# Two query tiles projected from tokens that are not yet normed, with an early reload of the tokens

### What is the reference?

```python
def layer(h, ...):
    m, ... = token_mixers(rmsnorm(h, norm1_w), ...)   # mix = [GLA | SSD];  out = mix @ w_out
    h = h + m
    h = h + peer(rmsnorm(h, norm2_w), peer_wq, peer_k1, peer_k2, peer_u, peer_v)

def rmsnorm(x, w):
    return x * lax.rsqrt(jnp.mean(x * x, axis=-1, keepdims=True) + EPS) * w

def peer(t, w_q, ...):
    q = (t @ w_q)               # 1024 -> 8 heads x 128: eight query tiles
    # scores against two sets of 128 keys, top 16, then 16384 experts: gelu(t . u) weighs v
```

### What does the change do?

The reload of the tokens goes into xn (free by then) in place of h, and is issued right after the first loads of the output weights, at the end of the input projections. GpSimd adds the GLA part in xn, and VectorE's add reads xn and writes h. Query tiles 28 and 29 are both projected from the tokens without norm factor, interleaved by k; tiles 30 to 35 keep the split form. ScalarE's split of tile 30 stands ahead of square 4 of the norm, the one of tile 31 behind all squares, and the one of tile 32 behind the evictions of both raw tiles, which themselves stand behind all eight copies xh.

```diff
+N_RAW = N_FEAT + KT
+N_SPLIT = N_RAW + 2
@@ sync engine (transfers)
             for j in range(4):
                 sp.wait_ge(proj_done, N_FEAT - 3 + j)
                 load_out(j, 0)
+            for k in range(KT):
+                sp.dma_start(xn[:, k, :], d["xT"][:, k, :]).then_inc(x_reloaded, 16)
...
-            sp.wait_ge(y_copied, TILES)
             sp.wait_ge(part_done, KT)
             load_out(3, 1)
-            for k in range(KT):
-                sp.dma_start(h[:, k, :], d["xT"][:, k, :]).then_inc(x_reloaded, 16)
@@ TensorE
-            def project_raw(n):
-
+            for n in range(N_RAW, N_SPLIT):
                 pe.wait_ge(ring_loaded[n % 4], 16 * (n // 4 + 1))
                 wait_proj_evacuated(pe, n)
-                for k in range(KT):
-                    pe.wait_ge(raw_ready, KT + k + 1)
+            for k in range(KT):
+                pe.wait_ge(raw_ready, KT + k + 1)
+                for n in range(N_RAW, N_SPLIT):
                     for x in range(2):
                         mm = pe.matmul(bank[2 * (n % 2) + x][:, 0:PHALF], ring[:, n % 4, k * P:(k + 1) * P],
                                        xn[:, k, META + x * PHALF:META + (x + 1) * PHALF], start=(k == 0), stop=(k == KT - 1))
-                    mm.then_inc(part_done if k < KT - 1 else proj_done, 1)
-
-            project_raw(N_FEAT + KT)
+                    if k == KT - 1:
+                        mm.then_inc(proj_done, 1)
+                    elif n == N_SPLIT - 1:
+                        mm.then_inc(part_done, 1)
...
-            for n in range(N_FEAT + KT + 1, N_PROJ):
-                pe.wait_ge(qlo_ready, n - N_FEAT - KT)
+            for n in range(N_SPLIT, N_PROJ):
+                pe.wait_ge(qlo_ready, n - N_SPLIT + 1)
                 wait_proj_evacuated(pe, n)
@@ ScalarE
             def weighted(k):
                 if k == 4:
                     act.wait_ge(x_added, KT)
-                    split_q(N_FEAT + KT + 1)
-                if k == 6:
-                    split_q(N_FEAT + KT + 2)
+                    split_q(N_SPLIT)
                 act.wait_ge(proj_dve, k + 1)
...
-            split_q(N_FEAT + KT + 3)
+            split_q(N_SPLIT + 1)
             for k in range(KT):
                 act.wait_ge(normed, norm_base[2] + k + 1)
                 act.activation(xh[:, k, :], xn[:, k, META:T], ACT.Copy).then_inc(xh_ready, 1)
-                if k == 4:
-                    from_pair(N_FEAT + KT, qh[:, 0, :], half=PHALF)
+            for n in range(N_RAW, N_SPLIT):
+                from_pair(n, qh[:, n - N_RAW, :], half=PHALF)
+            split_q(N_SPLIT + 2)
@@ VectorE
-                dve.tensor_tensor(h[:, k, :], h[:, k, :], part(k), ALU.add).then_inc(proj_dve, 1)
+                dve.tensor_tensor(h[:, k, :], xn[:, k, :], part(k), ALU.add).then_inc(proj_dve, 1)
...
-                    dve.wait_ge(proj_done, N_FEAT + KT + 1)
+                    dve.wait_ge(proj_done, N_SPLIT)
                 dve.tensor_tensor(xn[:, k, META:T], xn[:, k, META:T], sq[:, 0, META:T], ALU.mult).then_inc(normed, 1)
...
-            dve.wait_ge(proj_act, N_FEAT + 1)
-            dve.tensor_tensor(qh[:, 0, :], qh[:, 0, :], sq[:, 0, META:T], ALU.mult).then_inc(proj_dve, 1)
+            for hh in range(N_SPLIT - N_RAW):
+                dve.wait_ge(proj_act, N_FEAT + hh + 1)
+                dve.tensor_tensor(qh[:, hh, :], qh[:, hh, :], sq[:, 0, META:T], ALU.mult).then_inc(proj_dve, 1)
@@ GpSimd
-                pool.tensor_tensor(h[:, k, :], h[:, k, :], gla_out[k], ALU.add).then_inc(x_added, 1)
+                pool.tensor_tensor(xn[:, k, :], xn[:, k, :], gla_out[k], ALU.add).then_inc(x_added, 1)
-            for n in range(N_FEAT + KT + 1, N_PROJ):
-                pool.wait_ge(qhi_ready, n - N_FEAT - KT)
-                if n == N_FEAT + KT + 3:
-                    pool.wait_ge(xl_ready, KT)
+            for n in range(N_SPLIT, N_PROJ):
+                pool.wait_ge(qhi_ready, n - N_SPLIT + 1)
```

More of the change, by code:

```diff
@@ L1085, in project_raw @@
                                        xn[:, k, META + x * PHALF:META + (x + 1) * PHALF], start=(k == 0), stop=(k == KT - 1))
-                    mm.then_inc(part_done if k < KT - 1 else proj_done, 1)
-            project_raw(N_FEAT + KT)
+                    if k == KT - 1:
+                        mm.then_inc(proj_done, 1)
+                    elif n == N_SPLIT - 1:
+                        mm.then_inc(part_done, 1)
             def first_scores(hh):
                 pe.wait_ge(proj_act, N_FEAT + hh + 1)
-                pe.wait_ge(proj_dve, KT + 1)
+                pe.wait_ge(proj_dve, KT + min(hh, 1) + 1)
                 if hh >= 2:
@@ L1098, in first_scores @@
                 mm.then_inc(head_scored, 1)
-            for n in range(N_FEAT + KT + 1, N_PROJ):
-                pe.wait_ge(qlo_ready, n - N_FEAT - KT)
+            for n in range(N_SPLIT, N_PROJ):
+                pe.wait_ge(qlo_ready, n - N_SPLIT + 1)
                 wait_proj_evacuated(pe, n)
-                split_product(2 * (n % 2), n % NU, n == N_FEAT + KT + 1).then_inc(proj_done, 1)
-                if n == N_FEAT + KT + 1:
+                split_product(2 * (n % 2), n % NU, n == N_SPLIT).then_inc(proj_done, 1)
+                if n == N_SPLIT:
                     pe.wait_ge(hsm_keys_loaded, 32)
-                if n >= N_FEAT + KT + 2:
-                    first_scores(n - N_FEAT - KT - 2)
+                first_scores(n - N_SPLIT)
             first_scores(PH - 2)
@@ L1460, in _ @@
                     split_q(n + 3)
-                if n >= N_FEAT + KT + 2:
-                    copy_head(n - N_FEAT - KT - 2)
+                copy_head(n - N_SPLIT)
             def gelu(n, j, round_=None):
```

### What did one profiled run look like?

How to read it: one execution, slowest core, us unless ns; L and a number is a source line. 1 busy time by engine, 2 the same in 40 slices (tenths; PEclk the granted TensorE clock), 3 DMA queues, 4 the chain that set the end, 5 groups by cost and what they waited for, 6 DMA issues and landing times.

```text
span 1927.8 us, 27626 instructions
## 1 busy us (share of the span) xinstructions
PE 1900.4 (99%) x10369; PEld 1704.7 (88%) x10369; DVE 1197.3 (62%) x2251; ACT 608.8 (32%) x926; POOL 1057.1 (55%) x683
## 2 busy tenths in 40 slices
PE   8999999999999999999999999999999999999997
PEld 4688788789999999999999999999999999999996
DVE  4657235878978877884343331134777777777776
ACT  3412133333332332323233332233333333333333
POOL 0000001323687878888888888846666666666311
PEclk9999999999999999999999999999999999999998
DMA  4495131223455555655555557778999999999971
GB/s 159 139 337 201 45 113 35 94 105 110 122 121 134 117 136 119 135 124 136 123 129 124 123 132 182 169 236 302 319 324 329 326 326 330 318 335 324 332 258 51
DMA packets 237280, 365.11 MB, mean 189 GB/s; under 512 B 87778, under 2 KB 178419, under 8 KB 236531
## 3 DMA queue, kind: packets, MB, share of 16 engines
q1 hardware_dynamic: 163570, 294.40, 45.8%
q0 software_dynamic: 72448, 67.41, 16.7%
q10 hardware_dynamic: 1152, 1.84, 0.3%
HBM read 290.17 MB, written 73.38 MB: 189 GB/s over the span
## 4 chain that ended last, share of the span: by engine, by line
PE 95%; DVE 3%; DMA 0%; issue 0%; ACT 0%; SPq 0%; POOL 0%; DVEq 0%; ACTq 0%
PE bank L1128 32%; PE bank L1215 32%; PE bank L1137 10%; PE bank L620 8%; PE bank L1072 2%; PE bank L638 1%; PE bank L995 1%; PE bank L1047 1%; PE bank L1119 1%; PE bank L727 1%; PE bank L1172 1%; PE bank L631 1%; DMA h<-in_xT 0%; PE bank L972 0%; PE bank L983 0%
## 5 line engine op out<-in xcount | busy, mean ns | idle before, releaser
L2233 POOL DMA_INDIRECT gates_scratch<-gate_val,gate_at x384 | 643.3, 1675 | 138.8 <-issue 115.5
L1215 PE MATMUL bank<-W,vsp 128*128 128x448 f32 x3072 | 623.1, 365 | 0.0
L1215 PEld LDWEIGHTS bank<-W,vsp 128*128 128x128 f32 x3072 | 576.8, 188 | 45.7
L1128 PE MATMUL bank<-xh,usp 128*128 128x448 f32 x2048 | 593.6, 366 | 0.0
L1128 PEld LDWEIGHTS bank<-xh,usp 128*128 128x128 f32 x2048 | 384.8, 188 | 30.4 <-issue 0.2
L1128 PE MATMUL bank<-xl,usp 128*128 128x448 f32 x1024 | 374.0, 365 | 0.0
L2006 DVE TENSOR_TENSOR usp<-ring,usp 128x1024 fp32r<-128x1024 f32 x120 | 144.5, 1221 | 329.2 <-ACT usp L1446 328.9
L2116 DVE TENSOR_TENSOR vsp<-ring,vsp 128x1024 fp32r<-128x1024 f32 x128 | 156.9, 1226 | 180.0 <-ACT vsp L1533 180.0
L2252 POOL DMA_INDIRECT picked<-in_v,row_index x128 | 149.1, 1165 | 186.0 <-DVE acc L2135 163.0
L2259 POOL DMA_INDIRECT hid_b<-own_hidden_scratch,hid_index x128 | 189.2, 1478 | 59.1 <-issue 38.7
L1128 PEld LDWEIGHTS bank<-xl,usp 128*128 128x128 f32 x1024 | 192.5, 188 | 14.2
(11 more groups left out here) (336 smaller groups left out, 1715.7 us busy)
## 6 DMA issues: line engine op xcount, KB each, us to landing
ring<-in_u SPq DMA_DIRECT2D x128, 512.0 KB, 3.7
ring<-in_v SPq DMA_DIRECT2D x128, 512.0 KB, 5.5
hidden_scratch<-gl SPq DMA_DIRECT2D x128, 224.0 KB, 2.0
xn<-hidden_scratch SPq DMA_DIRECT2D x128, 224.0 KB, 5.8
G<-gates_scratch SPq DMA_DIRECT2D x120, 224.0 KB, 4.8
gates_scratch<-zero SPq DMA_DIRECT2D x32, 768.0 KB, 8.8
ring<-in_wproj SPq DMA_DIRECT2D x36, 512.0 KB, 3.9
own_hidden_scratch<-glo SPq DMA_DIRECT2D x64, 128.0 KB, 1.7
```

The source lines that it names most:

```text
L1128: mm = pe.matmul(bank[b][:, 0:TA], w, src[:, k, 0:TA], start=(k == 0 and w is hi and src is xh), stop=(k == KT - 1 and w is lo))
L1215: mm = pe.matmul(bank[(k + 4) % 8][:, 0:TA], w, W[:, n % 4, z, :], start=(n == 0 and w is hi and z == 0), stop=(n == NE - 1 and w is lo))
L2233: pool.indirect_dma_start(gates_flat, bass.IndirectOffsetOnAxis(ap=gate_at[0:r, i, x:x + 1], axis=0), gate_val[0:r, i, hh, x - hh * TOPK:x ...
```

### How long did it take before?

| what | before |
|---|---|
| median of 3 runs | 1929.94 us |
| profiled execution | 1929.73 us, span 1927.8 us |
| TensorE (PE) busy | 1900.4 us, 99% |
| VectorE (DVE) busy | 1197.3 us, 62% |
| ScalarE (ACT) busy | 608.8 us, 32% |
| GpSimd (POOL) busy | 1057.1 us, 55% |
| mean granted TensorE clock | 0.997 |

### What was predicted before the run?

TensorE, busy 99% of the span, was taken as the bound, so only its gaps and work count. The reload's 4.8 us mostly lost again on ScalarE, and the raw pair's +0.9, gave +2.9 us: 1932.8 us, range 1928.5 to 1936.0.

### What happened to the run time?

New time over old: 1.0026, so close to no change.

The changed kernel takes 1934.92 us (median of 14 runs, 1933.25 to 1937.23) against 1929.66 us before (14 runs): ratio 1.0026, 95% interval 1.0019 to 1.0033, so 5.3 us or 0.27% slower. The profiled execution took 1934.65 us, with a span of 1932.9 us against 1927.8.

What follows compares the result with a forecast made beforehand.

Steps and rivals of the forecast that it cites:

- same: Whole kernel: time counted as unchanged, chance 0.53, against faster 0.13 and slower 0.34.
- the forecast's centre: Whole kernel: +2.9 us, middle of the +2 to +4 us expected in all.
- this chain: Split of tile 30 at 380.4 delays square 4 to 381.5, then VectorE's sixth step; TensorE stands 5 us.
- VectorE's sixth step: VectorE's step needing square 4 for the running sum: starts at 382.2 instead of 376.6, takes 4.2 us.
- the forecast's middle: Last output product: ends at 392 to 394 us against 391.1, despite the reload's 4.8 us.
- The reload's gain: Wait before the third output product and its low clock: about 3.1 + 1.7 = 4.8 us come free.
- The raw pair: Two raw tiles: 1.6 us saved, 2.5 us of wait for bank 0's eviction, sum +0.9 us.
- The saving: Raw tiles at 2 x 7.7 = 15.4 us replace 7.7 and a split product of 9.3: 1.6 us saved.
- The other side: ScalarE's wait costs less than thought and the reload's 4.8 us stay: about 1926 us; faster had 0.13.

### Why was the prediction right, and where its sizes were off?

The forecast was 1932.8 us with a range of 1928.5 to 1936.0; 1934.92 lies in it. Its likeliest case was "same" (0.53); the time came out 0.27% above the kernel before, with an interval (1.0019 to 1.0033) clear of 1, on the side of the forecast's centre. The centre was +2.9 us where +5.3 us was measured.

- **The main cause.** The changed kernel is slower because ScalarE's split of query tile 30 was moved ahead of square 4 of the norm, while its weights land only after output product 5. ScalarE stands 9.88 us, VectorE 6.39 us for square 4, TensorE 5.85 us for VectorE's XWm. The kernel before with this move alone took 1937.72 us against 1929.78 (+7.9); the changed kernel with the split put back ahead of square 6 took 1926.81 us against 1934.92 (-8.1). The forecast named this chain, with the split at 380.4 us (measured 380.72) and square 4 at 381.5 (measured 381.68). That these times agree so closely is in part luck: output product 5, which the load of the weights waits for, ended at 377.46 us and not at 376.5, and the split began 3.26 us after it and not 3.9.
- **Its size was too small.** The forecast let VectorE's sixth step take 4.2 us and the last output product end at 392 to 394 us. The step took 5.7 us (382.40 to 388.11), as its sum of squares ran beside GpSimd's part of the split and took 2.43 us instead of 0.77; the product took 5.52 us with the clock partly at 0.50 and ended at 395.5. By the stages, the loss from product 6 to the raw products is 7.01 + 0.82 = 7.8 us, where the forecast's middle was 6.7 (393 against 391.1, on top of the 4.8 us gained): 1.1 us too little.
- **The reload's gain was right, with a term left out.** Forecast: 3.1 us of wait and 1.7 us of low clock, 4.8 in all. Measured in the stages around product 2: 3.29 + 1.69 = 4.98 us; the early reload alone made the kernel 4.1 us faster (1925.66 us). The forecast let GpSimd add while VectorE idles. That failed for the eighth sum, which came at 344.28 us and held VectorE: two XWm instructions (operands of TensorE's state product) took 2.12 us instead of 0.87. Product 0 started 1.0 us later in this trace, 0.84 of it from this and 0.16 from a later start of the work ahead. Together with the 1.1 us of the point above that is, to 0.1 us, what +2.9 lacks of the +4.9 in the traces.
- **The raw pair.** Forecast: 1.6 us saved by the pair, 2.5 us lost to the eviction behind the eighth norm multiply and copy, +0.9 in sum. Measured: a wait of 2.21 us, and +1.04 us for the whole stage. With the eviction put ahead of the eighth copy the wait was 0.28 us and the kernel took 1931.88 us, 3.0 less. The saving was the term that was too large. With the split put back and the eviction put earlier, both in the changed kernel, the stage took 59.30 us with 0.27 us of wait left in it, against 60.17 in the kernel before with the early reload alone: 0.9 us saved, or 1.1 without that wait. The pair took 15.68 us where 15.4 was forecast, and in the kernel before the raw product and the first split product took 16.8 (395.3 to 412.1), not 17.0. The medians of those two kernels, 1925.09 and 1925.66 us, don't part clearly: the 1.6 us of the forecast was not found.
- **The other side.** The forecast's strongest way out was that ScalarE's wait costs little and about 1926 us comes out. The reload's gain was there to keep, but not with the split ahead of square 4: with the split put back ahead of square 6 the changed kernel took 1926.81 us.

What each part costs, by the medians of separate kernels: early reload alone -4.1, split moved ahead of square 4 alone +7.9, raw pair with its late eviction +1.2 (the changed kernel with the split put back, less the early reload alone), sum +5.0 us against +5.3 measured. Why the earlier eviction gained 3.0 us in the median stays open, as the pair's stage is only 1.9 us shorter in its trace. The two traces are 3.29 us apart in all, and 1.20 of that lies ahead of output product 0: VectorE was held there in the changed kernel (2.12 us for two XWm) and not in the other (0.87). A second candidate is the clock: after the same wait of 2.21 us one trace had a low clock that cost 1.5 us and another had none. Neither was traced over many runs. In the same way it stays open why the two edits together gave 9.8 us and not 8.1 + 3.0.

### What carries over to other kernels?

An instruction that waits for a transfer holds all that stands behind it in its engine's order: before moving one forward, work out when its data lands in the new schedule, and what behind it another engine needs meanwhile. Here 9.9 us of waiting on an engine that is busy 32% of the span became 5.9 us of standing on the one that is busy 99%. When two products share banks with the next ones, put the eviction that frees the bank ahead of work that waits for the last product (1.9 us in the traces here). When gains and losses come in one change, run each part alone: the good part here was worth 4.1 us and was hidden.

### What did the runs show of the hardware that was not expected?

**The clock after a wait.** TensorE's granted clock after a wait of a few microseconds did not come out the same each time. After 3.13 us of waiting ahead of output product 2 the kernel before had 0.50 from 362.0 to 364.6 us; in the kernel before with only the split moved, a wait of 3.21 us at the same place was followed by 1.00. The first line is the kernel before, the other two are the kernel with the split moved:

```profile
362.00:364.60 2.60, 2.60 (x7) 1.72 (x6) 2.57 (x3) 1.35 (x2) 2.60 (x2) 0.50 0.00 0
...
360.40:362.00 1.60, 1.58 (x7) 1.36 (x8) 1.57 (x3) 0.00 (x0) 1.60 (x2) 1.00 0.00 0
362.00:365.00 3.00, 3.00 (x14) 2.29 (x13) 2.96 (x4) 1.38 (x2) 3.00 (x2) 1.00 0.00 0
```

After the 2.21 us behind the raw pair the changed kernel kept 1.00 (417 to 424 us), and the same kernel with the split put back ahead of square 6 had 0.50 (411.0 to 413.5 us), at a cost of 62.75 - 61.23 = 1.5 us. The changed kernel:

```profile
417.00:420.00 3.00, 3.00 (x23) 3.00 (x24) 1.43 (x3) 1.46 (x3) 1.47 (x1) 1.00 0.35 132
```

After each of the long waits ahead of product 7 (5.85, 5.77 and 5.83 us in three traces) the clock was at 0.50. What decides in the shorter cases is not shown. The Trainium skill, "TensorE: Matmul & The Clock Gate", Part 1, names the two levels as 1.2 and 2.4 GHz; 0.50 of full speed is the lower one.

**Who is held, VectorE or GpSimd.** When GpSimd's eighth sum and VectorE's two XWm fell together at 344 us, the five traces with the early reload came out in two ways. In the changed kernel the first XWm took 0.48 us and the second 1.72, 2.12 us together, while the sum took 1.70; with the split put back and the eviction put earlier as well it was 2.12 and 1.69. In the other three VectorE's two took 0.87 to 0.88 us and the sum 3.78 to 3.79, as here in the changed kernel with only the split put back:

```profile
344.75 0.87 DVE L1910 TENSOR_SCALAR XWm<-XW,cst 80x512 f32<-80x512 f32 x2
344.88 3.78 POOL L2212 TENSOR_TENSOR xn<-xn,sg 128x592 f32<-128x592 f32 x1 [5.33 <-ACT sg L1381]
```

In all five the sum starts 0.13 us after the first XWm and before the second, so the start times do not tell which engine will be held; what decides it stays open. The Trainium skill, "SBUF — State Buffer", section "SBUF: two separate sides", calls the port pair that the two engines share an exclusive lock: a GpSimd instruction, or a VectorE instruction in a two-port mode or with two inputs in SBUF (this last only against a GpSimd instruction that reads SBUF), has it for the whole instruction if it starts first, and the other one waits. The traces agree that one of the two waits, with 2.12 against 0.87 us on VectorE's side and 3.78 against 1.70 us on GpSimd's. They do not show that the first to start wins, as the same order of starts came out both ways.
